# Sample attention's score products in three 32-row column groups with zero-padded queries, and unread products in two waits of its entry

## The diff under test

Each score tile becomes three products of 128 rows by 32 columns, one for each key group, in column groups 0, 32 and 64 (`tile_position`). The query of group 2 is kept twice, once for each half of the partitions, with zeros in the other half (two more memsets); its product now reads all 128 partitions. `pen` and `cstat` move to an older buffer. Seven unread products stand before the wait for the compressed weights, six before the wait for the penalties.

```diff
-        qb2 = sb([P, NB, 32])
+        qb2 = sb([P, 2, NB, 32])
...
+            def three_scores(b, r, to, wide, narrow):
+                for g, (w, keys) in enumerate(((qb[:, b, 0:32], wide), (qb[:, b, 32:64], wide), (qb2[:, r, b, :], narrow))):
+                    one = nc.tensor.matmul(to[32 * g:32 * g + 32], w, keys, start=True, stop=True, tile_position=(0, 32 * g))
+                return one
             for b in range(NB):
                 c = slice(64 * b, 64 * b + 64)
-                nc.tensor.matmul(ps[0:64, 4, c], qb[:, b, :], kc[:, 0, c], start=True, stop=True)
-                last = nc.tensor.matmul(ps[64:96, 4, c], qb2[0:64, b, :], kc[0:64, 1, c], start=True, stop=True)
+                last = three_scores(b, 0, ps[:, 4, c], kc[:, 0, c], kc[:, 1, c])
...
                 for r in range(2):
-                    half = slice(64 * r, 64 * r + 64)
-                    nc.tensor.matmul(ps[0:64, 2 + r, 0:256], qb[:, b, :], win[:, 256 * r:256 * r + 256], start=True, stop=True)
-                    nc.tensor.matmul(ps[64:96, 2 + r, 0:256], qb2[half, b, :], win[half, WIN:WIN + 256], start=True, stop=True)
+                    three_scores(b, r, ps[:, 2 + r, 0:256], win[:, 256 * r:256 * r + 256], win[:, WIN:WIN + 256])
...
-                    nc.tensor.matmul(ps[0:64, 2, c], qb[:, b, :], proj[:, t, TP:TOK], start=True, stop=True)
-                    last = nc.tensor.matmul(ps[64:96, 2, c], qb2[0:64, b, :], proj[0:64, t + 1, TP:TOK], start=True, stop=True)
+                    last = three_scores(b, 0, ps[:, 2, c], proj[:, t, TP:TOK], proj[:, t + 1, TP:TOK])
...
                 for r in range(2):
-                    half = slice(64 * r, 64 * r + 64)
-                    nc.tensor.matmul(ps[0:64, r, :], qb[:, b, :], slc[:, :, 64 * r:64 * r + 64], start=True, stop=True)
-                    last = nc.tensor.matmul(ps[64:96, r, :], qb2[half, b, :], slc[half, :, P:P + 64], start=True, stop=True)
+                    last = three_scores(b, r, ps[:, r, :], slc[:, :, 64 * r:64 * r + 64], slc[:, :, P:P + 64])
...
             scores_s(0)
+            pe_unread(5, 7)
             pe.wait_ge(sa_cdve.sem, C_WEIGHTS)
...
+            pe_unread(5, 6)
             pe.wait_ge(sa_or.sem, 1)
             pe.wait_ge(sa_cdve.sem, PENALTIES)
...
             chain(nc.vector.memset(qb[:], 0.0))
+            for r in range(2):
+                other = slice(64 - 64 * r, P - 64 * r)
+                chain(nc.vector.memset(qb2[other, r], 0.0))
...
-                two = qb2[r].rearrange("p b (h e i) -> p e h b i", h=2, e=2)
+                two = qb2[r, r.start // 64].rearrange("p b (h e i) -> p e h b i", h=2, e=2)
```

More of the change, by code:

```diff
@@ L349, in build @@
         qb = sb([P, NB, 64])
-        qb2 = sb([P, NB, 32])
+        qb2 = sb([P, 2, NB, 32])
         stat = sb([S_ROWS, 2, 8])
         sgate = sb([S_ROWS, 24])
-        pen = sb([S_ROWS, NB, 16])
-        cstat = sb([S_ROWS, 4, NB])
+        flat = pc_bias.rearrange("p a h n -> p (a h n)")[0:S_ROWS]
+        pen = flat[:, 0:NB * 16].rearrange("p (b n) -> p b n", b=NB)
+        cstat = flat[:, NB * 16:NB * 20].rearrange("p (a b) -> p a b", a=4)
         place[0] = branch
```

## The computation

```python
lc = jnp.einsum('bqghd,bngd->bghqn', qb, kc) * scale     # compressed keys; also gives the importance of blocks
imp = jnp.einsum('bghqn,nj->bgqj', pc, overlap)
_, sel = lax.top_k(imp, k_sel)                           # blocks that the second softmax may see
ls = jnp.einsum('bqghd,bgqkd->bghqk', qb, kk) * scale    # selected keys
logits = jnp.einsum('bqghd,bkgd->bghqk', qb, kb) * scale # window of 512 keys
o_n = g[..., 0:1] * o_c + g[..., 1:2] * o_s + g[..., 2:3] * o_w
```

## Where the time went without the edit

| | before |
|---|---|
| median of 3 (lowest to highest) | 1817.03 us (1815.19 to 1822.54) |
| profiled execution, its time / span | 1830.99 us / 1829.3 us |
| mean granted clock of TensorE in it | 0.959 |
| TensorE matmul busy, share of the span | 1732.0 us, 95% |
| VectorE / ScalarE / GpSimd busy | 57% / 30% / 8% |
| a page of the cache (192 KB), issue to landing, median | 4.1 us |

### Its profile

The page is one execution under the profiler, slowest core; times in us unless marked ns, Lnnn a source line. Parts: engine busy times, 40 slices in busy tenths (PEclk is TensorE's granted clock), DMA queues, the critical chain, the costliest instruction groups (busy, mean ns, idle before and its releaser), DMA issues.

```text
span 1829.3 us, 28222 instructions
## 1 busy us (share of the span) xinstructions
PE 1732.0 (95%) x11446; PEld 1481.3 (81%) x11446; DVE 1041.7 (57%) x1386; ACT 550.9 (30%) x755; POOL 154.1 (8%) x155
## 2 busy tenths in 40 slices
PE   6999998999999999999999999999999757999998
PEld 6999985777787634579999979999977535999996
DVE  6776633454765534357776457776515835777642
ACT  5343211112135512234342234433202313333321
POOL 1000020000121313010000210110100001000020
PEclk9999998999999959999999999999999878999999
DMA  5445454212370405346675236766344451344432
GB/s 184 142 156 194 157 166 143 93 70 81 114 255 27 156 21 205 121 178 233 237 264 189 97 115 232 263 257 231 140 142 175 168 230 70 138 158 149 158 109 75
DMA packets 48813, 287.80 MB, mean 157 GB/s; under 512 B 7492, under 2 KB 18400, under 8 KB 24640
## 3 DMA queue, kind: packets, MB, share of 16 engines
q1 hardware_dynamic: 43184, 236.26, 36.3%
q0 software_dynamic: 5552, 50.46, 7.6%
HBM read 280.51 MB, written 41.62 MB: 176 GB/s over the span
## 4 chain that ended last, share of the span: by engine, by line
PE 84%; DVE 9%; ACT 3%; DMA 3%; issue 1%; POOLq 0%; POOL 0%; SPq 0%; DVEq 0%; ACTq 0%
PE ps L704 15%; PE ps L705 15%; PE ps L706 15%; PE ps L716 6%; PE ps L1382 6%; PE ps L1435 3%; PE ps L2371 2%; DVE w_lo L695 2%; PE ps L1638 2%; ACT w_hi L689 2%; PE ps L1306 2%; DVE mem L683 1%; PE ps L2084 1%; PE ps L2085 1%; DMA live<-in_w_fo 1%
## 5 line engine op out<-in xcount | busy, mean ns | idle before, releaser
L704 PE MATMUL ps<-x_hi,w_hi 128*128 128x320 f32 x1408 | 439.1, 312 | 29.1 <-DVE w_lo L695 22.5
L705 PE MATMUL ps<-x_lo,w_hi 128*128 128x320 f32 x1408 | 437.5, 311 | 0.0
L706 PE MATMUL ps<-x_hi,w_lo 128*128 128x320 f32 x1408 | 437.5, 311 | 0.0
L695 DVE TENSOR_TENSOR w_lo<-live,w_hi 128x2048 fp32r<-128x2048 f32 (+1 forms) x120 | 300.6, 2505 | 180.7 <-ACT w_hi L689 180.7
L689 ACT ACTIVATE w_hi<-mem 128x2048 fp32r<-128x2048 f32 (+1 forms) x120 | 250.3, 2086 | 259.5 <-DVE mem L683 259.5
L704 PEld LDWEIGHTS ps<-x_hi,w_hi 128*128 128x128 f32 x1408 | 266.5, 189 | 33.8 <-DVE w_lo L695 25.6
L705 PEld LDWEIGHTS ps<-x_lo,w_hi 128*128 128x128 f32 x1408 | 266.7, 189 | 0.0
L706 PEld LDWEIGHTS ps<-x_hi,w_lo 128*128 128x128 f32 x1408 | 266.5, 189 | 0.0
L704 PE MATMUL ps<-act_hi,w_hi 128*128 128x320 f32 x704 | 219.1, 311 | 7.0 <-DVE w_lo L695 7.0
L705 PE MATMUL ps<-act_lo,w_hi 128*128 128x320 f32 x704 | 218.2, 310 | 0.0
L706 PE MATMUL ps<-act_hi,w_lo 128*128 128x320 f32 x704 | 218.1, 310 | 0.0
(11 more groups left out here) (395 smaller groups left out, 1943.0 us busy)
## 6 DMA issues: line engine op xcount, KB each, us to landing
live<-in_w_fi SPq DMA_DIRECT2D x88, 1024.0 KB, 4.8
live<-in_w_fo SPq DMA_DIRECT2D x32, 1408.0 KB, 6.2
mem<-in_dil SPq DMA_DIRECT2D x16, 1152.0 KB, 11.1
out_old_dil<-in_old_dil POOLq DMA_DIRECT2D x8, 2032.0 KB, 9.2
live<-in_w_even SPq DMA_DIRECT2D x12, 1024.0 KB, 4.9
live<-in_w_gate SPq DMA_DIRECT2D x8, 1024.0 KB, 4.9
out_old_dil<-in_old_dil POOLq DMA_DIRECT2D x8, 1008.0 KB, 7.6
mem<-in_slc SPq DMA_DIRECT2D x32, 192.0 KB, 4.1
```

The lines of the kernel that those rows point to most:

```text
L695: nc.vector.tensor_tensor(w_lo[:, slot, 0:w], ring[:, slot, 0:w], w_hi[:, slot, 0:w].bitcast(F32), ALU.subtract).then_inc(w_split.sem, 1)
L704: nc.tensor.matmul(out, wh, hi, start=first_k, stop=False)
L705: nc.tensor.matmul(out, wh, lo, start=False, stop=False)
L706: return nc.tensor.matmul(out, wl, hi, start=False, stop=last_k)
```

## Measured

Faster: a run takes 1.0% less time than it did.

| | before | after |
|---|---|---|
| median of 6 (lowest to highest) | 1817.30 us (1815.19 to 1822.54) | 1798.85 us (1792.80 to 1806.52) |
| profiled execution, its time / span | 1830.99 / 1829.3 us | 1805.11 / 1803.4 us |

The ratio is 0.9899, with a 95% interval of 0.9868 to 0.993: the change takes off 18 us, 1.0%. In a second timing, beside other runs of before (1822.10 us, 11 runs), the changed kernel took 1800.73 us, 0.9902 (0.9871 to 0.9934).

A forecast was written before the change was run, and what follows sets the result against it. TensorE alone was taken to bound the samples' stretch; 21 to 29 us less in seven iterations and 8 to 11 us or nearly nothing at the entry made 30 us less, 1787 us, 8 times in 10 between 1772 and 1807.

The forecast's parts named there:

- the mechanism: Selection and window scores: the three column groups overlap, a tile costs about one product; a sample's selection scores 4.0 to 2.0 us.
- the likeliest case: Whole kernel: iterations and entry together save 30 us, giving 1787 us.
- this step: Score tiles: products on different columns overlap as the outputs' three 32-column groups do, so a tile costs about one product.
- bring the clock up early: Entry: if the unread products do this, 8 to 11 us are gained; if not, nearly nothing.
- these limits: Iterations: 6.6 us of TensorE, about 7.3 us through the copies, about 8 us with loads of about 9 us.
- the time of seven iterations before the change: Samples' stretch: 86 us, the first two at half clock, become 57 to 65 us, 21 to 29 us less.
- The forecast of slower: Samples' stretch: waiting TensorE stays at half clock, iterations take about 12 us, time about 1827 us; chance of slower 0.04.

## Afterwards

### Why the prediction was right, and too large

The direction, the mechanism and the range (1772 to 1807 us) held; the likeliest case, 30 us less and 1787 us, was too much for the 18 us and 1798.85 us measured. Below, the samples' stretch is the time from the first gate product to the first output projection: an entry, and then the iterations, one for each sample.

**The main cause is the overlap of the three products of a score tile, and it needs the zero padding.** At full clock two 512-wide tiles fell from 4.0 to 1.94 us. With the third product put back on 64 partitions, and all else as changed, they took 3.95 us, an iteration took 10.5 us at full clock as with the old products, and the kernel stood at 1.0001 of before (0.9967 to 1.0035). Twice as many partitions, half of them zeros, is what lets the third product run beside the other two. The Trainium skill, "TensorEngine Tiling (Array Packing)", Key Properties, says that a change of tiling mode drains the engine; this agrees, since the 64-partition products took 4.2 us for four by themselves while the 128-partition ones overlapped. No run measures the drain apart from this. The prediction did not name this condition: it expected the overlap from the different columns, and from the outputs, which already ran in three column groups. Different columns alone did not bring it, so this step came out right by the padding, for a reason that was not in it, and that is luck.

**The unread products are not the gain.** Without them the change took 0.9849 of before (0.9778 to 0.9919), and alone they took 1.0024 (0.9995 to 1.0054). The prediction left open whether they would bring the clock up early; two profiles of the changed kernel show it both ways, 0.50 and 1.00 at 650 to 654 us.

**More than a third of the work removed became waits, as forecast.** Compare two executions with full clock all through the samples' stretch and the same unread products. With the old products TensorE is busy for 109.1 of the stretch's 114.2 us, with the new ones for 74.0 of 92.5. Of these 35 us the stretch gives 21.8: 6.5 at the entry, 14.4 in the seven iterations and 0.9 behind them. The other 13 us are added waits; in all TensorE now waits 7.0 us for the loads of the samples' caches and 5.2 us for ScalarE's copies of the turned weights, against 0.5 and 0.4 us. The prediction had an iteration need 6.6 us of TensorE but held at 7.3 us by the copies and at about 8 us by the loads, and these limits were about right. With the loads of the last five samples left out, an iteration took 7.5 us on average and 7.3 from the third on; with them 8.2 us (without the unread products) and 8.6 us at full clock, and 9.6 us where the clock fell behind a wait.

**The term that was sized wrong is the time of seven iterations before the change, 86 us, of which 21 to 29 were to go.** What it forecast for after, 57 to 65 us, held: 64.7 us in one profile and 59.7 us, at full clock, in another. But the 86 us were read from a profiled execution of 1830.99 us, and the gain was taken off a median of 1817.03. The eight profiles put the difference of executions into this stretch (time less stretch is 1699 to 1707 us in all), and the two of the kernel before show why: in one it was granted half clock from 640 to about 690 us, in the other from 638 to about 699, and it took 1830.99 and 1835.72 us.

An estimate from these numbers: at 1817 us the stretch would be about 114 us (1817 less 1703), and less 32 us of entry and 8 to 9 us behind the iterations some 72 to 74 us are left for the seven. At full clock they took 74.1 us with the old products and 59.7 with the new ones: 14 us less, not 21 to 29. An execution of 1817 us was not seen in a trace, but the mean granted clock of 30 timed executions of the kernel before fits: 0.969 to 0.970 in the three fastest, 0.956 to 0.960 in the four slowest. The entry also gave less than the 8 to 11 us forecast for an early full clock: from 32.1 us it fell to 25.7 us with it, and to 29.0 us without.

**The other side.** The forecast of slower needed half clock in all iterations. In one profile the clock fell behind the three waits for loads of 3.1, 2.6 and 2.7 us, for 3 to 7 us each time, and twice more, at the entry and in the last iteration; in another, with waits for loads of 1.2 to 1.7 us, it never fell in the stretch. The Trainium skill, "TensorE: Matmul & The Clock Gate", section "HAM oscillation — how this bites in real kernels", describes such waits for transfers, after which the next products start at the lower clock; the granted clock of 0.50 behind the three longer waits agrees.

### What to carry to other kernels

Here three products of 32 columns on the same number of partitions shared the array and cost about one product together (six in 1.94 us); if one of them has fewer partitions, padding it with zeros can be cheaper than leaving the array half empty. Before subtracting rows of a profile from a median, compare the profiled execution's own time with that median: if it is above, look for the stretch that holds the difference and size the term without it. And when TensorE gets faster, work out the period that the buffers and the loads allow, for that is what remains.

### What the runs showed of the hardware that was not expected

A 64-partition product of 512 columns beside two 128-partition ones, in a column group of its own, cost its full time (four in 4.2 us), although neither columns nor results overlap. The outputs show it on a small scale: from start to start, a step of three 64-partition products took 0.24 us among 128-partition steps of 0.13 to 0.15 us. And the same kernel was granted half clock for part of the stretch in one execution and full clock in all of it in another (1805.11 and 1792.35 us, 103.2 and 92.5 us), with the same work before it; what decides this stays open.
